# Projection stage: TensorE's loop over groups starts two products later, the short chunk is third, and the gate weights are split before k's squares

## The diff under test

The short chunk is now third of six. TensorE's loop starts with b's first product: c's and h's first products of the next group ("opening") now stand at the end of a turn of the loop, ahead of the sums of k's last chunk; the loop makes three turns, and the fourth group stands behind it as straight code. There the last sums of k come behind the second of the six gate products. The gate weights are loaded ahead of the last store of k, and split on GpSimd between q's and k's last squares.

```diff
--- before.py
+++ after.py
@@ -47,7 +47,8 @@
 
 
     cuts = [0] + [LONG * i // 5 // 2 * 2 + 1 for i in range(1, 5)] + [LONG]
-    return [(max(a - 1, 0), min(z + 1, LONG), a, z) for a, z in zip(cuts, cuts[1:])] + [(LONG, T, LONG, T)]
+    long = [(max(a - 1, 0), min(z + 1, LONG), a, z) for a, z in zip(cuts, cuts[1:])]
+    return long[:2] + [(LONG, T, LONG, T)] + long[2:]
 
 
 CHUNKS = chunks()
@@ -427,6 +428,9 @@
                     store("q", c, g)
                     if last:
                         load("q", g + 1, ("q", g))
+                if c == NC - 1 and not more:
+                    computed(sp, "q", NC - 1, g)
+                    sp.dma_start(whole[3][:, :, 0:16], dram["w_ab"]).then_inc(w_loaded[3], 16)
                 store("k", NC - 1, g)
 
             for j in "chbq":
@@ -439,8 +443,6 @@
             with sp.Fori(0, G - 1) as g:
                 iteration(g, True)
             iteration(G - 1, False)
-
-            sp.dma_start(whole[3][:, :, 0:16], dram["w_ab"]).then_inc(w_loaded[3], 16)
             for c in range(NCH):
                 sp.wait_ge(ab_set, c + 1)
                 sp.dma_start(ab_rows[:, c * CH:(c + 1) * CH], side[c % 2][0:16, 0:CH]).then_inc(side_stored[c % 2], 16)
@@ -466,6 +468,12 @@
                 n, cols = norm_no(j, c), even(geometry(c)[3])
                 pool.wait_ge(squared, g * NORMS + (n + 1))
                 pool.tensor_tensor(sq_low[:, 0:cols], sq[:, 0:cols], sq_high[:, 0:cols].bitcast(F32), ALU.subtract).then_inc(sq_split, 1)
+
+            def split_gates():
+                pool.wait_ge(w_loaded[3], 16 * (G + 1))
+                pool.tensor_copy(high[3][:, :, 0:16], whole[3][:, :, 0:16]).then_inc(w_high, 1)
+                pool.wait_ge(w_high, G * 7 + 1)
+                pool.tensor_tensor(low[3][:, :, 0:16], whole[3][:, :, 0:16], high[3][:, :, 0:16].bitcast(F32), ALU.subtract).then_inc(w_split[3], 1)
 
             def iteration(g, more):
 
@@ -479,6 +487,8 @@
                     if c == NC - 1 and more:
                         split("c", g + 1, g * 7 + 8)
                     squares_low("q", c, g)
+                    if c == NC - 1 and not more:
+                        split_gates()
                     squares_low("k", c, g)
                 if more:
                     for i, j in enumerate("hbq"):
@@ -489,10 +499,6 @@
             with pool.Fori(0, G - 1) as g:
                 iteration(g, True)
             iteration(G - 1, False)
-            pool.wait_ge(w_loaded[3], 16 * (G + 1))
-            pool.tensor_copy(high[3][:, :, 0:16], whole[3][:, :, 0:16]).then_inc(w_high, 1)
-            pool.wait_ge(w_high, G * 7 + 1)
-            pool.tensor_tensor(low[3][:, :, 0:16], whole[3][:, :, 0:16], high[3][:, :, 0:16].bitcast(F32), ALU.subtract).then_inc(w_split[3], 1)
 
         @block.tensor
         def _(pe):
@@ -520,12 +526,16 @@
                 pe.matmul(nbank[n % 2][:, 0:cols], weights[:, :], sq_high[:, 0:cols], start=True, stop=False)
                 pe.matmul(nbank[n % 2][:, 0:cols], weights[:, :], sq_low[:, 0:cols], start=False, stop=True).then_inc(nready[n % 2], 1)
 
-            with pe.Fori(0, G) as g:
-                for c in range(NC):
+            def opening(g):
+                job("c", 0, g)
+                job("h", 0, g)
+
+            def rest(g):
+                job("b", 0, g)
+                for c in range(1, NC):
                     job("c", c, g)
                     job("h", c, g)
-                    if c:
-                        sums("b", c - 1, g)
+                    sums("b", c - 1, g)
                     job("b", c, g)
                 for c in range(NC):
                     if c:
@@ -537,9 +547,17 @@
                     job("k", c, g)
                     job("v", c, g)
                     sums("q", c, g)
+
+            opening(0)
+            with pe.Fori(0, G - 1) as g:
+                rest(g)
+                opening(g + 1)
                 sums("k", NC - 1, g)
+            rest(G - 1)
             pe.wait_ge(w_split[3], G + 1)
             for c in range(NCH):
+                if c == 2:
+                    sums("k", NC - 1, G - 1)
                 pe.wait_ge(free[c], G * (UNITS // 6) + 1)
                 product(bank[c][0:16, 0:CH], 3, 16, c * CH, (c + 1) * CH).then_inc(ready[c], 1)
```

## The program it belongs to

```python
h = rmsnorm(x, norm1_g)
proj = h @ w_in                                # 1024 -> 3600 columns
bch, qkv, z, ab = proj[..., :c0], proj[..., c0:c1], proj[..., c1:c2], proj[..., c2:]
# conv_mixer
y = b_gate * depthwise_conv_centred(c_gate * h, conv_w)
y = rmsnorm(y.reshape(bn, t, CONV_GROUPS, CONV_WIDTH // CONV_GROUPS), ...)
# deltanet_mixer
qkv = jax.nn.silu(depthwise_conv_centred(qkv, conv_w))
q = l2norm(q.reshape(bn, t, DN_HEADS, DN_DK)) * (DN_DK ** -0.5)
k = l2norm(k.reshape(bn, t, DN_HEADS, DN_DK))
# ab: 16 columns of decays and betas
```

## Baseline

| what | value |
|---|---|
| time, median of three runs (range) | 2893.54 us (2893.27 to 2898.09) |
| span of the profiled execution | 2895.5 us |
| projection, first product to last | 72.5 to 895.4 us |
| TensorE busy, whole span | 2605.8 us (90%) |
| TensorE busy in 90 to 264 us, granted clock | 169.85 of 174.00 us, 1.00 |
| TensorE busy in 264 to 272 us, granted clock | 1.90 of 8.00 us, 0.50 |
| the same in 462 to 470 us | 1.31 of 8.00 us, 0.50 |
| TensorE busy in 853 to 868 us, granted clock | 1.72 of 15.00 us, 0.61 |
| VectorE, ScalarE, GpSimd busy in 272 to 462 us (190 us) | 107.76, 74.94, 38.83 us |
| one matmul to the next, 410 or 412 columns / 256 columns | 0.187 / 0.12 us |
| one matmul to the next just after the first border of groups, 410 columns | 0.34 us, until 275.84 us |
| split of one weight tile on GpSimd: cast, then subtraction | 1.04 + 2.40 us |
| load of a weight tile, issue to landing (median) | 3.8 us |

### Its profile

How to read it: one execution, slowest core, us unless ns; L and a number is a source line. 1 busy time by engine, 2 the same in 40 slices (tenths; PEclk the granted TensorE clock), 3 DMA queues, 4 the chain that set the end, 5 groups by cost and what they waited for, 6 DMA issues and landing times. The chain is left out here.

```text
span 2895.5 us, 44875 instructions
## 1 busy us (share of the span) xinstructions
PE 2605.8 (90%) x14945; PEld 2310.2 (80%) x14946; DVE 1840.1 (64%) x2201; ACT 1017.0 (35%) x2174; POOL 1279.8 (44%) x949
## 2 busy tenths in 40 slices
PE   4998998998986999999979995798999999999991
PEld 3998998998984899999968884586787888878770
DVE  6366465574562777777763335879867766688783
ACT  6154163262362343343432222232233333333223
POOL 3122212212213667667632220465666666666660
PEclk6999999999997999999999997899999999999995
DMA  5012111111113222222124445398678777787777
GB/s 167 10 61 65 37 47 54 47 45 45 56 44 84 68 67 78 62 67 81 30 97 145 145 146 216 125 315 307 191 226 271 232 232 232 241 297 237 229 263 275
DMA packets 223043, 408.22 MB, mean 141 GB/s; under 512 B 14408, under 2 KB 103736, under 8 KB 222904
## 3 DMA queue, kind: packets, MB, share of 16 engines
q1 hardware_dynamic: 207624, 350.91, 34.8%
q0 software_dynamic: 15296, 55.59, 8.2%
HBM read 326.01 MB, written 80.44 MB: 140 GB/s over the span
## 5 line engine op out<-in xcount | busy, mean ns | idle before, releaser
L502 PE MATMUL project_proj<-hT_high,project_w_high 128*128 128x412 f32 (+3 forms) x1392 | 476.5, 342 | 26.6 <-POOL project_w_low L463 9.5
L502 PE MATMUL project_proj<-hT_low,project_w_high 128*128 128x412 f32 (+3 forms) x1392 | 475.4, 342 | 0.0
L502 PE MATMUL project_proj<-hT_high,project_w_low 128*128 128x412 f32 (+3 forms) x1392 | 475.1, 341 | 0.0
L1889 PE MATMUL experts_h<-experts_w_high,experts_xT_high 128*128 x832 | 338.7, 407 | 20.4 <-DVE experts_w_low L1789 12.5
L1789 DVE TENSOR_TENSOR experts_w_low<-experts_w_whole,experts_w_high 128x2048 fp32r<-128x2048 f32 x128 | 335.0, 2617 | 4.4
L468 POOL TENSOR_TENSOR project_squares_low<-project_squares_whole,project_squares_high 128x410 fp32r<-128x410 f32 (+1 forms) x72 | 77.8, 1080 | 586.7 <-ACT project_squares_high L590 586.7
L1889 PE MATMUL experts_h<-experts_w_low,experts_xT_high 128*128 x832 | 333.6, 401 | 0.0
L1889 PE MATMUL experts_h<-experts_w_high,experts_xT_low 128*128 x832 | 328.6, 395 | 0.0
L502 PEld LDWEIGHTS project_proj<-hT_high,project_w_high 128*128 128x128 f32 (+1 forms) x1392 | 261.7, 188 | 33.3 <-issue 20.9
L1787 DVE CAST experts_w_high<-experts_w_whole 128x2048 fp32r<-128x2048 f32 x128 | 199.3, 1557 | 112.5 <-DMA experts_w_whole<-in_w_dram 112.2
L502 PEld LDWEIGHTS project_proj<-hT_low,project_w_high 128*128 128x128 f32 (+1 forms) x1392 | 261.8, 188 | 5.0 <-issue 0.9
(11 more groups left out here) (302 smaller groups left out, 5514.6 us busy)
## 6 DMA issues: line engine op xcount, KB each, us to landing
experts_w_whole<-in_w_dram SPq DMA_DIRECT2D x128, 1024.0 KB, 8.7
experts_w_whole<-in_w_dram SPq DMA_DIRECT2D x32, 2048.0 KB, 13.3
delta_qkv<-feat SPq DMA_DIRECT2D x36, 768.0 KB, 4.9
project_w_whole<-in_w_tiles_dram SPq DMA_DIRECT2D x28, 512.0 KB, 3.8
feat<-project_out SPq DMA_DIRECT2D x48, 205.0 KB, 2.0
x_rows<-output_x SPq DMA_DIRECT2D x19, 512.0 KB, 6.3
xn_rows<-output_xn SPq DMA_DIRECT2D x19, 512.0 KB, 6.4
normalise_x<-in_x_dram SPq DMA_DIRECT2D x18, 512.0 KB, 3.6
```

What stands on the lines that cost most here:

```text
L502: r = pe.matmul(dst, w[s][:, kt, 0:m], x[:, kt, lo:hi], start=kt == 0 and i == 0, stop=kt == KD - 1 and i == 2)
L1889: m = pe.matmul(out[:, :], x[p][:, kt, :], w, start=kt == 0 and i == 0, stop=kt == KD - 1 and i == 2)
```

## On the chip

Faster: a run takes 1.0% less time than it did.

The changed kernel takes 2868.17 us (median of 4 runs, 2866.01 to 2869.08); the kernel before took 2895.82 us in the same comparison. The ratio is 0.9899, with a 95% interval of 0.9886 to 0.9912: 28 to 29 us less. The profiled execution has a span of 2866.4 us against 2895.5.

The account below looks back on a forecast made before the run. It took TensorE as the projection's limit, nearly always busy at full clock. Likeliest 15 us saved at three borders and 2.9 at the gates, together about 18 off 2893.54 us, gave 2875.5 us, range 2867 to 2884.

Parts of the forecast that it names:

- The jump of the loop keeps its 3 us at two borders, perhaps three: Group borders: the loop's jump still costs TensorE 3 us of issue at two borders, perhaps at the third.
- q's last sums no longer wait, because the last chunk is long: Group borders: c's split should be over before q's squares, so the 3.00 us wait for q's last squares goes.
- k's sums wait for nothing behind two products: Group borders: k's sums, now behind two products, lose their wait of 4.12 us for k's squares.
- h's split, behind k's squares on GpSimd, makes a new wait of 3.3 us per border: Group borders: h ready 8.2 us after v's end but wanted at 4.9, a new wait of about 3.3 us each.
- Up to 7 us more if the clock still falls: Group borders: up to 7 us on top of the 16 to 19 us remaining, if TensorE's clock still falls.
- The slow case that I priced: Borders' two gaps keep the clock halved through h's and b's products: 9 us each, about 2902 us; chance of slower 0.02.
- The gates save 2.9 us: Projection's end: gates start after about 10.8 instead of 14.1 us; with k's sums moved among them, 2.9 us saved.
- Nothing lost elsewhere: Rest of the projection: the forecast counted no new loss outside borders and gates, 0 for b.

## Looking back

### Why the prediction was wrong in size

I forecast 18 us less, and 27.7 us less was measured. The direction and the place were right. **What makes the kernel faster is that at each of the three borders between groups TensorE stands still once, for 3.08 us, and no longer three times, for some 10 us in all.** Counted from the spacing of its matmuls, the borders cost 40.8 us before and 15.4 after. A border is the stretch from one group's last sums to the next group's products at full speed; "issue" is idle time for which the profile names nobody.

- *The jump of the loop keeps its 3 us at two borders, perhaps three* (6 to 9 us). This is the step that failed. After the change issue costs 0, 0.2 and 0 us there. Before, the jump stood right behind the wait for k's squares and k's two sums, and 2.97, 3.27 and 2.87 us of issue followed. After, the last wait ahead of it is that for h's split, and h's 24 matmuls and k's two sums lie between. Two runs show it from both sides: with the jump moved behind c's and h's products and TensorE's order of work kept, the product behind the sums started after 0.21 us instead of 3, and the jump showed as 0.65 and 0.52 us at its new place; with a wait put right ahead of k's sums and the jump in the changed kernel, 3.50 and 3.41 us of issue came back and the time rose from 2868.2 to 2875.1 us. I had taken a time that was seen in one place for a property of the jump. The packets of the transfers show what goes with it: at each turn of the loop one more block of 16384 bytes is moved on the queue of kind "instruction" that otherwise moves one per 128 matmuls, and the product behind the jump starts 2.6 to 3.1 us after that transfer starts. Before, it started 0.6 to 0.7 us after the last matmul ahead of the jump; with h's product ahead it started 2.0 to 2.3 us before it. The Trainium skill ("Runtime: NRT & Kernel Launch", Instruction fetch mechanics) says that a taken branch to a page outside the current window forces a fetch before execution can continue. The traces agree: one block is moved at each turn of the loop and none where the loop is left. The Trainium skill ("Advanced Engine Details and Errata", Engine Queue Depths) gives TensorE a queue of 64 instructions; as an estimate, at two instructions (a weight load and a matmul) per 0.187 us that is 6.0 us of work. The traces show less: with 48 matmuls, 9 us of work, ahead of the jump, the transfer still started only 1.9 and 2.1 us before the last of them, and part of the 3 us stayed visible. No run here measured the depth itself.
- *q's last sums no longer wait, because the last chunk is long.* Right: three waits of 2.8 to 3.1 us are gone; at the first border the split of c's weights ended at 254.48, q's low squares at 255.57, and q's sums started at 258.30. With only the loop rotated the kernel took 2880.8 us, with the short chunk moved to third place as well 2870.8.
- *k's sums wait for nothing behind two products.* Right: three waits of 4.0 to 4.1 us are gone.
- *h's split, behind k's squares on GpSimd, makes a new wait of 3.3 us per border.* Right: 3.08 us, three times.
- *Up to 7 us more if the clock still falls.* It does, to 1.2 GHz behind a single gap of 3.08 us, for 10 or 11 matmuls; waits and jump apart, the borders lose some 6 us (15.4 less 9.2 and 0.2). Before, they lost 40.8 less 30.2 us of waits and issue, 10.6 in all, where I had counted about 7. The slow case that I priced, two products at half clock, was put at 9 us per border; at the spacing of 0.34 us that I had read it is 7.3, and it did not occur.
- *The gates save 2.9 us.* By spacing it was 5.2 us. The chain from v's end over q's last store to the gate weights took 9.9 us, not 10.8 (v's end is about 829.8, the gates start at 839.70), and the half clock behind it was shorter, up to 843.5 us, 3.8 us long instead of 5.4. With the gate part alone put back the kernel took 2870.8 us, so by the medians it brings 2.7 us, a difference that the intervals of the two kernels do not separate from none.
- *Nothing lost elsewhere.* Missed: the sums of b's last squares waited 1.19, 1.48, 1.01 and 0.64 us, and with their restarts cost 3.8 us more than before. One of VectorE's three taps (multiplications of the convolution) for b's last chunk fell beside GpSimd's subtraction for z's split: the second took 2.66 instead of 0.65 us in two groups, the first 2.28 and 1.90 instead of 0.43 in the others. With that split moved behind b's squares the taps took 0.43 and 0.65 us and the wait was gone (z's product then waited 2.21 us).

The terms: predicted 15 for the borders, 3 for the gates, 0 for b; measured 25.4, 5.2 and -3.8, and 0.8 from the stage's first products, which ran less long at low clock; the change does not touch those, so they are no effect of it. With the jump's 6 to 9 us at nothing, my sum would have given 24 to 27 us. That this comes so near to 27.7 is partly luck: 3.8 us too little for the borders before and 2.3 too little for the gates stand against 3.8 too much for b.

### What to carry to other kernels

Put the jump of a hardware loop, and what an engine waits for last in a turn, behind work that waits for nothing: here most of the jump's 3 us and all of the 4 us for k's squares were hidden so, while 3.08 us for h's split stayed, because that split ended later than the work ahead of it. A gap in one place is not the price of the instruction that stands there; ask what lay between it and the last wait. And where an engine is given time back, look at which pairs of VectorE and GpSimd instructions now overlap: with only the jump moved, half a microsecond of shift gave back 7.6 of the 8.3 us gained at the borders.

### What the runs showed of the hardware

- A jump of TensorE's loop showed as 2.87 to 3.50 us of issue with two matmuls between it and the last wait, and as 0 to 0.74 us with 26 or 48. The product behind it started 2.6 to 3.1 us after a transfer of 16384 bytes on a queue of kind "instruction" had started. Leaving the loop showed neither.
- The same gap of 3.08 us ahead of h's product was followed by 1.2 GHz at eight of nine borders (three kernels), and by 2.4 GHz at one; a gap of 2.21 us by 1.2 GHz twice and by 2.4 GHz twice in one kernel.
- A tap of VectorE, which reads two tiles in on-chip memory, lasted until just after GpSimd's subtraction had ended: one of 0.48 us took 2.50 us, one of 0.65 us 2.66. The Trainium skill ("SBUF — State Buffer", Who interferes with whom) says that a VectorE instruction with two inputs in that memory contends with a GpSimd instruction that reads it. The trace agrees for these taps. It also shows a one-input multiplication of 256 columns at 2.43 us instead of 0.35, in the kernel with only the jump moved, while c's weights were split:

```profile
257.74 2.56 POOL L463 TENSOR_TENSOR project_w_low<-project_w_whole,project_w_high 128x1024 fp32r<-128x1024 f32 x1
...
258.02 2.43 DVE L670 TENSOR_SCALAR project_out<-project_raw,cw_qkv 128x256 f32<-128x256 f32 x1
```

- VectorE's reciprocal was not slowed by such an overlap: 2.70 us beside the subtraction from 350.74 in the kernel before, and 2.71 without one.
